# The gate rows of an mLSTM cell on Trainium2: built by TensorE from the gate column itself, in place of matrices spread by GpSimd

**Trace summary.** How to read it: one execution, slowest core, us unless ns; L and a number is a source line. 1 busy time by engine, 2 the same in 40 slices (tenths; PEclk the granted TensorE clock), 3 DMA queues, 4 the chain that set the end, 5 groups by cost and what they waited for, 6 DMA issues and landing times. The chain is left out here.

```text
span 3132.1 us, 44430 instructions
## 1 busy us (share of the span) xinstructions
PE 3057.8 (98%) x16130; PEld 2673.1 (85%) x16130; DVE 1427.0 (46%) x3441; ACT 1109.8 (35%) x3138; POOL 931.7 (30%) x792
## 2 busy tenths in 40 slices
PE   7999999999999989999999999999869999999999
PEld 6999999999999978888888888788658888888887
DVE  4555556565655566614233255730263523334151
ACT  4666666666666553211111122211353211111120
POOL 4444444444444422222222222222212222222221
PEclk9999999999999989999999999999889999999999
DMA  5223222232322242111111111112111111111112
GB/s 185 63 66 89 76 78 79 73 89 65 89 77 80 66 152 70 48 47 48 48 53 49 48 48 48 41 48 74 48 61 47 48 48 48 47 53 49 48 47 81
DMA packets 144102, 205.00 MB, mean 65 GB/s; under 512 B 29820, under 2 KB 109327, under 8 KB 143887
## 3 DMA queue, kind: packets, MB, share of 16 engines
q1 hardware_dynamic: 141582, 197.96, 20.2%
q10 hardware_dynamic: 2304, 4.20, 0.4%
HBM read 176.92 MB, written 25.17 MB: 65 GB/s over the span
## 5 line engine op out<-in xcount | busy, mean ns | idle before, releaser
L69 PE MATMUL ps_qk<-w_hi,first_hid_hi 128*128 128x384 f32 x1536 | 535.8, 349 | 18.4 <-POOL w_lo L980 14.2
L71 PE MATMUL ps_qk<-w_hi,first_hid_lo 128*128 128x384 f32 x1536 | 516.7, 336 | 0.0
L70 PE MATMUL ps_qk<-w_lo,first_hid_hi 128*128 128x384 f32 x1536 | 516.3, 336 | 0.0
L1058 POOL TENSOR_TENSOR first_w_lo<-first_raw,first_w_hi 128x1024 fp32r<-128x1024 f32 x96 | 235.2, 2450 | 799.2 <-ACT first_w_hi L1054 797.3
L1058 POOL TENSOR_TENSOR second_w_lo<-second_raw,second_w_hi 128x1024 fp32r<-128x1024 f32 x72 | 175.0, 2431 | 610.5 <-ACT second_w_hi L1054 610.5
L69 PEld LDWEIGHTS ps_qk<-w_hi,first_hid_hi 128*128 128x128 f32 x1536 | 289.8, 189 | 25.0 <-DVE first_hid_lo L778 19.9
L70 PEld LDWEIGHTS ps_qk<-w_lo,first_hid_hi 128*128 128x128 f32 x1536 | 290.8, 189 | 0.0
L71 PEld LDWEIGHTS ps_qk<-w_hi,first_hid_lo 128*128 128x128 f32 x1536 | 289.8, 189 | 0.0
L1054 ACT CAST first_w_hi<-first_raw 128x1024 fp32r<-128x1024 f32 x92 | 96.6, 1051 | 538.3 <-PE ps_o L71 217.4
L1016 POOL TENSOR_TENSOR rs<-var,minus_half 128x4 f32<-128x4 f32 x192 | 193.5, 1008 | 236.2 <-DVE var L860 236.1
L69 PE MATMUL second_ps<-second_hid_hi,second_w_hi 128*128 128x512 f32 x640 | 250.4, 391 | 12.2 <-DVE second_hid_lo L1445 12.1
(11 more groups left out here) (423 smaller groups left out, 6933.7 us busy)
## 6 DMA issues: line engine op xcount, KB each, us to landing
raw<-in_wqkv SPq DMA_DIRECT2D x192, 192.0 KB, 2.4
first_raw<-in_w SPq DMA_DIRECT2D x64, 512.0 KB, 3.3
second_raw<-in_w SPq DMA_DIRECT2D x64, 512.0 KB, 3.2
v_dram<-v_out SPq DMA_DIRECT2D x192, 64.0 KB, 1.5
w_bc<-share_dram SPq DMA_DIRECT2D x48, 256.0 KB, 4.4
v_raw<-v_dram SPq DMA_DIRECT2D x32, 256.0 KB, 2.9
first_raw<-in_vo_pieces SPq DMA_DIRECT2D x16, 512.0 KB, 3.2
bias<-bias_dram SPq DMA_DIRECT2D x16, 256.0 KB, 3.3
```

The lines of the kernel that those rows point to most:

```text
L69: pe.matmul(out, a_hi, b_hi, start=first, stop=False)
L70: pe.matmul(out, a_hi, b_lo, start=False, stop=False)
L71: return pe.matmul(out, a_lo, b_hi, start=False, stop=last)
L1058: pool.tensor_tensor(self.lo[:, n % 2, :], self.raw[:, n % self.RAW, :], self.hi[:, n % 2, :].bitcast(F32), ALU.subtract).then_inc(self.lo ...
```

**Starting point.**

- median of 3 executions: 3132.26 us
- the profiled execution: 3133.86 us
- its span, first to last instruction: 3132.1 us
- PE busy: 3057.8 us (98%)
- DVE busy: 1427.0 us (46%)
- ACT busy: 1109.8 us (35%)
- POOL busy: 931.7 us (30%)
- mean granted clock of TensorE: 0.991
- cell phase: from 2228.6 to 2329.1 us

**Computes.**

```
def step(carry, xs):
    c_prev, n_prev, m_prev = carry
    qc, kc, vc, ic, fc = xs
    bcum = jnp.cumsum(fc, axis=-1)
    d = jnp.where(causal, bcum[..., :, None] - bcum[..., None, :] + ic[..., None, :], -jnp.inf)
    m_t = jnp.maximum(bcum + m_prev[..., None], jnp.max(d, axis=-1))
    inter = jnp.exp(bcum + m_prev[..., None] - m_t)
    wts = jnp.einsum('bhtd,bhsd->bhts', qc, kc) * jnp.exp(d - m_t[..., None])
    num = inter[..., None] * jnp.einsum('bhvd,bhtd->bhtv', c_prev, qc) + jnp.einsum('bhts,bhsv->bhtv', wts, vc)
    den = inter * jnp.einsum('bhd,bhtd->bht', n_prev, qc) + jnp.sum(wts, axis=-1)
    hc = num / jnp.maximum(jnp.abs(den), jnp.exp(-m_t))[..., None]
...
```

**Patch.** The spread matrices go, with the semaphore spread_done. The column itself becomes the stationary matrix, read 128 times by an access pattern of step zero, and the fp32r identity is the moving one: out[t, s] = sum over k of a[k] * ident[k, s] = a[s]. Each head has its own column, so there are eight matmuls of 128 columns (4 heads, high and low part) where two of 512 columns stood. The mask matmul stays.

```
@@ mlstm_cell_phase
-        spread_hi, spread_lo = sb("spread_hi", [P, 2, MH, P], F32R), sb("spread_lo", [P, 2, MH, P], F32R)
...
-            def spread(c):
-                if c >= 2:
-                    pool.wait_ge(rows_mm, c - 1)
-                for part, out in ((plan.a_hi, spread_hi), (plan.a_lo, spread_lo)):
-                    ins = pool.tensor_tensor(out[:, c % 2], ident[:].rearrange("p (o s) -> p o s", o=1).to_broadcast([P, MH, P]),
-                                             part[:, c, :].bitcast(F32).rearrange("p (h o) -> p h o", o=1).to_broadcast([P, MH, P]),
-                                             ALU.mult)
-                ins.then_inc(spread_done, 1)
-
-            spread(0)
             pool.memset(state[:], 0.0).then_inc(built, 1)
             pool.memset(minus_half[:], -0.5).then_inc(built, 1)
             pool.memset(sums[:], 0.0).then_inc(built, 1)
-            spread(1)
             pool.wait_ge(built, 3)
-            spread(2)
             for c in range(CHUNKS):
-                if c + 3 < CHUNKS:
-                    spread(c + 3)
                 pool.wait_ge(tail, 5 * c + 4)
...
             def rows(c):
-                pe.wait_ge(spread_done, c + 1)
                 if c >= 2:
                     pe.wait_ge(W_done, c)
-                flat = lambda t: t.rearrange("p h s -> p (h s)")
-                pe.matmul(ps_row[c][:], plan.ident[:], flat(plan.mask[:]), start=True, stop=False)
-                pe.matmul(ps_row[c][:], plan.ones[:], flat(spread_hi[:, c % 2]), start=False, stop=False)
-                pe.matmul(ps_row[c][:], plan.ones[:], flat(spread_lo[:, c % 2]), start=False, stop=True).then_inc(rows_mm, 1)
+                pe.matmul(ps_row[c][:], plan.ident[:], plan.mask[:].rearrange("p h s -> p (h s)"), start=True, stop=False)
+                for h in range(MH):
+                    for part in (plan.a_hi, plan.a_lo):
+                        mm = pe.matmul(ps_row[c][:, h * P:(h + 1) * P], part[:, c, h:h + 1].to_broadcast([P, P]), plan.ident[:],
+                                       start=False, stop=h == MH - 1 and part is plan.a_lo)
+                mm.then_inc(rows_mm, 1)
```

More of the change, by code:

```diff
@@ L1751, in mlstm_cell_phase @@
         og_in = [sem(f"og_in{i}") for i in range(2)]
-        built, spread_done, rows_mm = sem("built"), sem("spread_done"), sem("rows_mm")
+        built, rows_mm = sem("built"), sem("rows_mm")
         E_done, scored, k_turned, W_done, W_turned = sem("E_done"), sem("scored"), sem("k_turned"), sem("W_done"), sem("W_turned")
```

**Effect.** Run time stayed within half a per cent, down by 0.2%.

Over 17 runs of each kernel on the same chips the changed kernel took 3127.95 us in the median, from 3126.3 to 3129.35. The ratio to the kernel before is 0.998, 95% interval 0.9974 to 0.9987, so some 6 us faster, 0.2% of 3134.92. That is the median of the kernel before without two disturbed runs of over 4000 us, which are no part of the ratio. The forecast was 3126.3 us, beside the 0.2% bound between same and faster.

What follows compares the result with a forecast made beforehand. The cell's chain of short steps, with no engine full, was taken as the bound. +2.6 - 0.8 - 4.7 - 4.7 = -7.6 us from the profiled 3133.86 gave 3126.3 us, range 3124.3 to 3131.5.

Steps and rivals of the forecast that it cites:

- TensorE, rows 2 to 7: Steady chunks: eight 128-column matmuls at 0.111 us replace two 512-column ones, +0.43 us a chunk, six times, +2.6 us.
- The start: Cell's start: TensorE no longer waits for the first spread pair; -0.8 us, ends -1.2 and 0.
- the two cases of the step: At rows(1): clock still low leaves 0.4 us gained at turn_weights(0); clock already risen keeps 1.2 us.
- DVE behind POOL: factor and r_den no longer stand still during POOL's spreads, in four chunks; -4.7 us, ends 0 and -4.8.
- the check by the chunk without spreads: Check without instruction durations: the full-clock chunk without POOL's spreads, 10.16 against 11.16 us, is 1.00 us shorter.
- The clock: TensorE's gap ahead of rows() shrinks to some 1.3 us, so the two slow low-clock chunks go; -4.7 us.
- Rival B: Around rows(): clock falls all the same, one to both falls stay, 3128.0 to 3131.0 us; chance 0.27.
- Rival C: Small matmuls: step-zero weight loads aren't hidden, 0.39 us each in place of 0.111, 3148.7 us; chance 0.05.
- Rival D: Chunks: num then waits for carried or PE, gap stays 2.35 us, clock falls as before, 3135.7 us; chance 0.08.

Runs made afterwards that it cites:

- e5: Kernel before with eight small matmuls for rows(0) and rows(1) only, POOL's spreads kept from chunk 2 on; 3133.71 us, 0.9999 of before.
- e2: Kernel before with eight spread buffers in place of two, all filled ahead of POOL's loop, TensorE's matmuls as before; 3126.36 us, 0.9976 of before.
- e1: Changed kernel with POOL's spread pairs for chunks 4 to 7 put back, their output read by nobody; 3137.56 us, 1.0011 of before.
- e3: Kernel before with eight unused 512-column matmuls put into TensorE's idle time ahead of rows(4) to rows(7); 3129.57 us, 0.9988 of before.
- e4: Changed kernel with rows(c+2) behind head(c,1) on TensorE in place of ahead of it; 3118.89 us, 0.9951 of before.
- e7: e4 with turn_y(c-2,0) behind head(c,2) in place of ahead of it; 3119.19 us, 0.9952 of before.
- e8: e7's TensorE order, small matmuls for rows(0) and rows(1) only, e2's early-filled spread matrices for the rest; 3118.01 us, 0.9947 of before.

**Why the prediction was right.**

By its own steps, on the profiled executions. The cell's -7.41 us, against -7.6 forecast, add up by chunk as 0.50 less at the start, 0.37 more in the second chunk, then -1.11, -3.60, -0.63, -2.32, +0.38, and nothing behind.

- TensorE, rows 2 to 7: +2.6 forecast, 0.37 x 6 = +2.2 found. The price of a small matmul was right (0.11 from one to the next, 0.105 over the eight, against 0.111). What was missed is that the mask now starts 0.74 us after W starts (2280.71 to 2281.45) where it took 0.83 (2284.95 to 2285.78). That gives back nearly 0.1 us a chunk. It goes with rows() waiting for one semaphore in place of two, and isn't shown to come of it.
- The start: -0.8, found -0.5 here and -1.4 in e5. Both lie where the two cases of the step were put, and the -0.8 between them was never measured.
- DVE behind POOL: -4.7, found 1.48 in the first of the four chunks (10.80 to 9.69, plus the 0.37) and 1.0 in each of the others, -4.5. The first chunk cost more because factor came just behind the start of the first spread there and stood still for nearly all of it. In the kernel before:

```profile
2254.98 1.04 POOL L1774 TENSOR_TENSOR mc_spread_hi<-ident,plan_a_hi 128x512 fp32r<-128x512 f32 x1
2255.10 0.94 DVE L1911 TENSOR_TENSOR mc_factor<-mc_r_den,mc_rms 128x4 f32<-128x4 f32 x1
```

The sum of the durations holds this, the check by the chunk without spreads (1.00, so 4.0 for four) doesn't. That check also set side by side two chunks "with the same PE and ACT work", which they aren't by the earlier trace rows (8.81 and 9.33 us of PE, 6.45 and 6.12 of ACT); e2, with 10.16 us in chunks whose PE and ACT work is that of the 11.16 one (8.81 and 6.46), gives the same 1.00 rightly. e1 shows the cause.

- The clock: -4.7, found 2.96 and 1.68, -4.6, with e3 as proof. No fall is left in the cell up to its last chunks in either execution of the changed kernel, nor in e2, e4, e7, e8. Rival B's reason, that small matmuls keep the clock less well, didn't show. The Trainium skill's rule for it, in "TensorE: Matmul & The Clock Gate", section A second HAM failure mode: psum-queue depth-cycling, that short idle times between groups of matmuls make the clock swing, isn't seen at gaps of 1.18 to 1.26 us, one a chunk: 1.00 in every chunk.
- Rival C, loads of step zero: dead. The eight follow at 0.105 us. The Trainium skill's 81 ns for such a stream, on the same page, section Back-to-back issue gap, isn't reached either; the measurement decides.
- Rival D, DVE gains nothing: dead. The chunks are shorter by what the blocking had cost, and num of head(c+1,0) still starts without a wait.

The four terms missed by -0.4, +0.3, +0.2 and +0.1 us, so each was right by itself and little of the sum is luck.

What was off is the time, 3127.95 against 3126.3. The profiled execution took 3129.09 us with a span of 3127.3, 4.8 less than before. The cell's gain is there, but two other parts of the program were longer, by 2.6 us together, and the sum had no term for either; the time is inside the range by the room that was left above for rival B, which is another reason. The cell began 1.23 us later (2229.85 against 2228.62); over the ten profiled executions, with the program alike up to there, this moment lies anywhere from 2228.37 to 2229.85. And behind the cell it took 804.35 us in place of 802.97. Busy time by stretch of the second dense block, 19 to 21 and 21 to 24 us behind the cell's end, before:

```profile
2348.13:2350.13 2.00, 2.00 (x10) 1.63 (x10) 0.69 (x1) 0.79 (x2) 0.00 (x0) 1.00 0.00 0
2350.13:2353.13 3.00, 3.00 (x15) 2.49 (x14) 0.00 (x0) 0.45 (x1) 0.00 (x0) 1.00 0.00 0
```

and after:

```profile
2341.95:2343.95 2.00, 2.00 (x8) 1.52 (x7) 0.69 (x1) 0.99 (x2) 0.00 (x0) 0.60 0.33 135
2343.95:2346.95 3.00, 3.00 (x11) 2.40 (x10) 0.00 (x0) 0.25 (x1) 0.00 (x0) 0.70 0.00 0
```

The granted clock falls there once, behind a gap that both kernels have. PE, before and after:

```profile
2346.42 0.49 PE L69 MATMUL second_ps<-second_hid_hi,second_w_hi 128*128 128x512 f32 x1 [2.34 <-DVE second_hid_lo L1445]
...
2341.22 0.50 PE L69 MATMUL second_ps<-second_hid_hi,second_w_hi 128*128 128x512 f32 x1 [2.32 <-DVE second_hid_lo L1445]
```

It fell in both profiled executions of the changed kernel (0.66 over the 5 us). It fell in e2 too, sooner, right behind a gap of 2.06 us (2337.47 to 2340.97 at the low clock), so that only the end of it lies in these stretches (0.82). In the other seven profiles, before among them, it didn't fall there (1.00). What lies behind the cell takes 804.35 and 804.51 us in the two executions of the changed kernel, 803.97 in e2 and 802.74 to 803.08 in the other seven, so such a fall costs 1.0 to 1.5 us. Why it comes in these three is open: that the cell's new length sets it is a guess, and no run tests it.

**What to carry to other kernels.**

An engine with time to spare is not free company: two POOL instructions of 1 us beside four-column DVE work cost this kernel 1.0 to 1.5 us a chunk, and in two chunks of four a fall of the clock behind them, 1.7 and 3.0 us; moving them to a place where DVE has nothing of the kind to do (e2) took that away just as removing them did, without the eight small matmuls. In a chain of short steps, ask of each instruction in a queue who needs it and who only stands behind it; putting rows() behind a head that doesn't need it gave once more what the change had given (7.7 us of the cell after 7.4). Once TensorE has no gap left, the order no longer matters and only its work does (e7 and e8). And read a stretch's granted clock before costing its steps: here a microsecond or more taken out of an idle gap of 2.36 or 2.76 us brought back another 1.7 or 3.0.

**What the runs showed that was not expected.**

- Eight wasted matmuls of 512 columns in each of four chunks, 2.2 us of TensorE, made the kernel before 4.6 us faster in the cell (e3, 100.51 to 95.90; its expectation had said so, the prediction had not).
- The mask starts 0.82 to 0.83 us after W's start in every kernel where rows() waits for spread_done besides W_done and TensorE stands idle for them (before, e2, e3, e5), and 0.74 us in the changed kernel and in e1, which has the late spreads but not the wait (2284.35 to 2285.09). The satisfied second wait is the likely cause. It isn't shown alone, since the matmuls behind the mask differ along with it.
- DVE's four-column instructions on two SBUF operands stand still until POOL's 1.04 us TENSOR_TENSOR ends (0.16 us become up to 0.94), while num and state, with an operand in PSUM, stay at 0.42 and 0.48 beside it. The Trainium skill, "SBUF — State Buffer", section SBUF: two separate sides, has this as an exclusive lock of a shared pair of ports; e1's end times agree to 0.03 us.
- Where the clock rises or falls moves whole parts by about 1 us and more from one kernel to the next (start: 0.2 to 0.65 us less than before, or 1.4; second block: 0, or 1.0 to 1.5 more), though the kernels do the same work there.
